# Log-weight rows of an mLSTM broadcast by DMA instead of TensorE transposes, with new token splits and buffer alignment

## The diff under test

The rows are stored once to two DRAM tensors, and every unit's rows are loaded into all partitions by a DMA that ScalarE issues one iteration ahead, into a buffer `Gt` of three slots instead of two. The exponentials and the mask read `Gt` in SBUF. `log_weights` and the column copies that fed it are gone, `k_transposes` moves to the head of the iteration, and `d_exp` goes ahead of `g_exp`. The three sub-blocks are 368, 368 and 352 tokens wide instead of 364, 364 and 360, and the large buffers start at multiples of 64 bytes instead of 32.

```diff
-SUBS = [(0, 364), (364, 364), (728, 360)]
+SUBS = [(0, 368), (368, 368), (736, 352)]
...
-        off += (size + 31) // 32 * 32
+        off += (size + 63) // 64 * 64
...
-    Gt = sb("Gt", [P, 2, MH, P], F32, n)
+    Gt = sb("Gt", [P, 3, MH, P], F32, n)
...
+        sp.dma_start(r_rows, re_).then_inc(s("rrow_st"), 16)
+        sp.dma_start(gl_rows, r_gl[:, T_P:T]).then_inc(s("rrow_st"), 16)
...
-        def log_weights(u):
-            c, off, n = unit_tokens(u)
-            wait(pe, "kw_done", u)
-            if u == 0:
-                wait(pe, "ko_evac", 1)
-                for h in range(MH):
-                    nc.tensor.transpose(ps[:, 0, 256 + h * n:256 + (h + 1) * n], glc[:, h:h + 1].broadcast_to([n, P]), ident[0:n, 0:n])
-            for h in range(MH):
-                last = nc.tensor.transpose(ps[0:n, 0, h * n:(h + 1) * n], r1c[0:n, c, h:h + 1].broadcast_to([n, n]), ident[0:n, 0:n])
-            last.then_inc(s("r1_done"), 1)
...
         def k_transposes(u):
             _, off, n = unit_tokens(u)
-            wait(pe, "mask_done", u + 1)
+            wait(pe, "kw_done", u)
+            if u == 0:
+                wait(pe, "ko_evac", 1)
...
+        def load_log_weights(u):
+            _, off, n = unit_tokens(u)
+            sem = s(f"r_ld{u % 3}")
...
+            wait(act, "qg_done", u - 2)
+            wait(act, "st_done", u - 3)
+            if u == 3:
+                wait(act, "dec_done", 1)
+            nc.scalar.dma_start(Gt[:, u % 3, :, :], r_rows[:, off:off + P].unsqueeze(0).broadcast_to([P, MH, P])).then_inc(sem, 16)
...
         for it in range(S_P4 - S_P3):
+            if it + 1 <= NC:
+                load_log_weights(it + 1)
             if it <= NC:
+                d_exp(it)
                 g_exp(it)
...
         def mask_weights(u):
             _, _, n = unit_tokens(u)
-            wait(dve, "g_done", u + 1)
+            dve.wait_ge(s(f"r_ld{u % 3}"), 32 if u == 0 else 16 * (u // 3 + (2 if u % 3 == 0 else 1)))
             wait(dve, "kw_done", u)
             m = causal if u else causal_s
-            TT(DT[0:n, :, 0:n], ps[0:n, 0, 0:MH * n].rearrange("p (h t) -> p h t", h=MH),
-               m[:].unsqueeze(1).broadcast_to([n, MH, n]), ALU.min).then_inc(s("mask_done"), 1)
+            r1 = Gt[:, u % 3, :, :] if u else Gt[0:T_S, 0, 2:4, :].rearrange("p a (h t) -> p (a h) t", t=T_S)
+            TT(DT[0:n, :, 0:n], r1, m[:].unsqueeze(1).broadcast_to([n, MH, n]), ALU.min).then_inc(s("mask_done"), 1)
```

More of the change, by code:

```diff
@@ L143, in build @@
     causal_s = small("causal_s", [T_S, T_S])
-    r1c = small("r1c", [P, NTILE, MH])
     r2c = small("r2c", [P, NTILE, MH])
     enm = small("enm", [P, NTILE, MH])
-    glc = small("glc", [T_S, MH])
     mpb = small("mpb", [P, NC, MH])
@@ L202, in build @@
     n = GI
-    Gt = sb("Gt", [P, 2, MH, P], F32, n)
[L204 to L213, removed]
+    Gt = sb("Gt", [P, 3, MH, P], F32, n)
+    DT = sb("DT", [P, MH, P], F32, n + 6144)
+    SD = sb("SD", [P, MH, P], F32, n + 8192)
+    kw = sb("kw", [P, MH, P], F32, n + 10240)
+    hs = sb("hs", [P, MH, P], F32, n + 12288)
+    Cst = sb("Cst", [P, MH, W1], F32, n + 14336)
+    Cs = sb("Cs", [P, DEC_B, W1], F32, n + 16416)
+    vmk = sb("vmk", [T_S, 2, W1], F32, n + 20544)
+    kws = sb("kws", [T_S, MH, P], F32, n + 21600)
+    SDs = sb("SDs", [T_S, MH, T_S], F32, n + 23648)
+    ITs = sb("ITs", [P, MH, W1], F32, n + 24672)
+    r_rows = nc.dram_tensor("r_rows", (MH, T), F32, kind="Internal").ap()
+    gl_rows = nc.dram_tensor("gl_rows", (MH, T_S), F32, kind="Internal").ap()
     hden = small("hden", [P, 4])
@@ L227, in build @@
     sg_za = sb("sg_za", [P, 2, T], F32, Fr + 32768)
-    sg = sb("sg", [P, 2, 364], F32, Fr + 32768 + 8 * T)
-    assert Fr + 32768 + 8 * T + 8 * 364 <= end
+    sg = sb("sg", [P, 2, 368], F32, Fr + 32768 + 8 * T)
+    assert Fr + 32768 + 8 * T + 8 * 368 <= end
     o_hl_s = sb("o_hl_s", [P, KT, 2, T_S], F32R, B + 12288)
@@ L729, in _ @@
             if it <= NC:
-                log_weights(it)
+                k_transposes(it)
             if 3 <= it <= NC + 1:
@@ L748, in _ @@
                 sample_round(it - 1)
-            if it <= NC:
-                k_transposes(it)
             project(10)
@@ L904, in _ @@
                 last.then_inc(s("cols_done"), 1)
+        def load_log_weights(u):
+            _, off, n = unit_tokens(u)
+            sem = s(f"r_ld{u % 3}")
+            if u == 0:
+                wait(act, "scored", N_ATT)
+                wait(act, "pv_done", N_ATT)
+                act.wait_ge(s("v_out"), 32)
+                act.wait_ge(s("att_ld"), 64)
+                act.wait_ge(s("rrow_st"), 32)
+                nc.scalar.dma_start(Gt[:, 0, 0:2, :].rearrange("p a (h t) -> p (a h) t", t=T_S),
+                                    gl_rows.unsqueeze(0).broadcast_to([P, MH, T_S])).then_inc(sem, 16)
+                nc.scalar.dma_start(Gt[0:T_S, 0, 2:4, :].rearrange("p a (h t) -> p (a h) t", t=T_S),
+                                    r_rows[:, T_P:T].unsqueeze(0).broadcast_to([T_S, MH, T_S])).then_inc(sem, 16)
+                return
+            wait(act, "qg_done", u - 2)
[3 more added lines that the diff above has]
+            nc.scalar.dma_start(Gt[:, u % 3, :, :], r_rows[:, off:off + P].unsqueeze(0).broadcast_to([P, MH, P])).then_inc(sem, 16)
         def exps(u):
@@ L943, in _ @@
                 A_(k_out[0:T_S, 1, :], ps[0:T_S, 0, P:2 * P], ACT.Copy).then_inc(s("ko_evac"), 1)
+            if it == N_ATT + 2 + 1:
+                load_log_weights(0)
             evac(S_P2 + it)
@@ L948, in g_exp @@
             c, _, n = unit_tokens(u)
-            wait(act, "r1_done", u + 1)
-            wait(act, "st_done", u - 2)
+            wait(act, "mask_done", u + 1)
             if u == 0:
-                act.wait_ge(s("v_out"), 32)
-                act.wait_ge(s("att_ld"), 64)
-                A_(Gt[:, 0, 0:2, :].rearrange("p h t -> p (h t)"), ps[:, 0, 256:512], ACT.Exp).then_inc(s("g_done"), 1)
-            else:
-                if u == 2:
-                    wait(act, "qg_done", 1)
-                    wait(act, "dec_done", 1)
+                A_(Gt[:, 0, 0:2, :], Gt[:, 0, 0:2, :], ACT.Exp).then_inc(s("g_done"), 1)
+            else:
                 for h in range(MH):
-                    last = A_(Gt[:, u % 2, h, :], ps[:, 0, h * P:(h + 1) * P], ACT.Exp, bias=mpb[:, c, h:h + 1])
+                    last = A_(Gt[:, u % 3, h, :], Gt[:, u % 3, h, :], ACT.Exp, bias=mpb[:, c, h:h + 1])
                 last.then_inc(s("g_done"), 1)
@@ L1001, in _ @@
                 A_(ITs[:, it // 2, :], ps[:, 4, IT0:IT0 + W1], ACT.Copy, scale=inter_msk[:, 0:1]).then_inc(s("it_evac"), 1)
-            if it <= NC:
-                d_exp(it)
             if it <= NC:
@@ L1177, in _ @@
         wait(dve, "cols_ps", 1)
[L1178 to L1181, removed]
+        for cs, n in COL_GROUPS:
+            CP(r2c[0:n, cs, :], row_cols(1, cs, n))
         CP(mpb[:], ps[:, 2, 0:NC * MH].rearrange("p (c h) -> p c h", h=MH)).then_inc(s("cols_dve"), 1)
@@ L1253, in q_gate @@
             wait(dve, "s_done", u + 1)
-            g = Gt[:, u % 2, :, :] if u else Gt[:, 0, 0:2, :].rearrange("p a (h t) -> p (a h) t", t=T_S)
+            g = Gt[:, u % 3, :, :] if u else Gt[:, 0, 0:2, :].rearrange("p a (h t) -> p (a h) t", t=T_S)
             q = qmT[:, :, off:off + n]
@@ L1270, in state @@
             for h in range(MH):
-                last = STT(out=Cst[:, h, :], in0=Cst[:, h, :], scalar=Gt[:, u % 2, h, P - 1:P],
+                last = STT(out=Cst[:, h, :], in0=Cst[:, h, :], scalar=Gt[:, u % 3, h, P - 1:P],
                            in1=ps[:, 4 + h // 2, (h % 2) * W1:(h % 2 + 1) * W1], op0=ALU.mult, op1=ALU.add)
@@ L1342, in _ @@
         for it in range(S_P4 - S_P3):
+            if it <= NC:
+                mask_weights(it)
             if it >= 3:
@@ L1348, in _ @@
                 h_denominator(done)
-            if it <= NC:
-                mask_weights(it)
             if 2 <= it <= NC + 1:
```

## The computation

```python
proj = xn @ w_in
...
b = jnp.cumsum(fc, axis=-1)
m_t = jnp.maximum(b + m[..., None], b + lax.cummax(ic - b, axis=ic.ndim - 1))
logD = b[..., :, None] - b[..., None, :] + ic[..., None, :] - m_t[..., :, None]
Dm = jnp.exp(jnp.where(causal, logD, -jnp.inf))
S = jnp.einsum('bhtd,bhsd->bhts', qc, kc) * Dm
g = jnp.exp(b + m[..., None] - m_t)
```

## The kernel as it stood

| what | before |
|---|---|
| median of three runs | 597.65 us (597.61 to 597.74) |
| the profiled execution, its time | 597.64 us |
| its span | 595.8 us |
| TensorE matmul busy | 578.6 us (97%) |
| TensorE in the chain of work that ended last | 97% |
| VectorE, ScalarE, GpSimd busy | 250.5, 213.6, 143.5 us |
| load of 128 KB of state in the mLSTM stage, issue to landing | 2.3 us |

### Profiler output for the unedited kernel

The page is one execution under the profiler, slowest core; times in us unless marked ns, Lnnn a source line. Parts: engine busy times, 40 slices in busy tenths (PEclk is TensorE's granted clock), DMA queues, the critical chain, the costliest instruction groups (busy, mean ns, idle before and its releaser), DMA issues.

```text
span 595.8 us, 9068 instructions
## 1 busy us (share of the span) xinstructions
PE 578.6 (97%) x3650; PEld 529.0 (89%) x3650; DVE 250.5 (42%) x470; ACT 213.6 (36%) x566; POOL 143.5 (24%) x147
## 2 busy tenths in 40 slices
PE   2999999999999999999999999999999999999996
PEld 2999999999988888889998989989999998888874
DVE  3753216700555555530056657525514436132323
ACT  3343123131465455452264546334322315021011
POOL 3410021231343443241203131116612221010001
PEclk9999999999999999999999999999999999999999
DMA  8431007121110110112103111121112324044231
GB/s 301 146 116 37 1 3 252 53 76 57 36 35 2 36 37 1 35 37 78 36 19 90 54 54 54 38 106 37 61 47 70 107 72 143 34 139 145 70 124 53
DMA packets 23346, 43.08 MB, mean 72 GB/s; under 512 B 3253, under 2 KB 14773, under 8 KB 23161
## 3 DMA queue, kind: packets, MB, share of 16 engines
q1 hardware_dynamic: 23304, 42.51, 21.3%
HBM read 35.47 MB, written 8.01 MB: 73 GB/s over the span
## 4 chain that ended last, share of the span: by engine, by line
PE 97%; DMA 1%; POOL 0%; DVE 0%; SPq 0%; ACT 0%; issue 0%; DVEq 0%; POOLq 0%; ACTq 0%
PE ps L523 51%; PE ps L462 8%; PE ps L464 8%; PE ps L463 8%; PE ps L571 3%; PE ps L609 3%; PE ps L591 2%; PE ps L678 1%; DMA wt_raw<-in_w_tok 1%; PE ps L656 1%; PE ps L690 1%; PE ps L482 1%; PE ps L680 1%; PE ps L466 1%; PE ps L467 1%; PE ps L663 1%
## 5 line engine op out<-in xcount | busy, mean ns | idle before, releaser
L523 PE MATMUL ps<-x_hl,w_hi 128*128 128x364 f32 (+1 forms) x1200 | 302.6, 332 | 0.5 <-ACT qaT L865 0.5
L523 PEld LDWEIGHTS ps<-x_hl,w_hi 128*128 128x128 f32 x1200 | 210.9, 188 | 8.7 <-issue 7.0
L523 PE MATMUL ps<-x_hl,w_lo 128*128 128x364 f32 (+1 forms) x600 | 197.9, 330 | 0.0
L523 PEld LDWEIGHTS ps<-x_hl,w_lo 128*128 128x128 f32 x600 | 112.8, 188 | 0.1
L314 POOL TENSOR_TENSOR w_lo<-w_raw,w_hi 128x1024 fp32r<-128x1024 f32 x14 | 34.9, 2494 | 88.5 <-ACT w_hi L842 88.5
L913 ACT ACTIVATE prob<-prob,nmx 128x256 f32<-128x256 f32 (+1 forms) x64 | 30.9, 484 | 51.4 <-DVE sd L1209 51.4
L1486 POOL TENSOR_TENSOR prob<-prob,rden 128x1024 f32<-128x1024 f32 (+1 forms) x16 | 28.7, 1792 | 73.3 <-DVE rden L1215 73.3
L462 PE MATMUL ps<-wt_hi,x_hl 128*128 128x324 f32 x128 | 41.9, 327 | 1.6 <-POOL wt_lo L1464 1.6
L464 PE MATMUL ps<-wt_hi,x_hl 128*128 128x324 f32 x128 | 41.0, 320 | 0.0
L463 PE MATMUL ps<-wt_lo,x_hl 128*128 128x324 f32 x128 | 40.8, 319 | 0.0
L1536 POOL TENSOR_TENSOR qmT<-qmT,sg 128x364 f32<-128x364 f32 (+1 forms) x24 | 24.9, 1038 | 58.9 <-DVE sg L1389 36.8
(11 more groups left out here) (226 smaller groups left out, 873.0 us busy)
## 6 DMA issues: line engine op xcount, KB each, us to landing
w_raw<-in_w_in_tiles SPq DMA_DIRECT2D x25, 512.0 KB, 3.4
x_raw<-in_x_prompt SPq DMA_DIRECT2D x8, 512.0 KB, 3.9
w_raw<-in_w_out_tiles SPq DMA_DIRECT2D x8, 512.0 KB, 3.2
x_res<-in_x_prompt SPq DMA_DIRECT2D x8, 512.0 KB, 4.3
out_y_prompt<-y_out SPq DMA_DIRECT2D x7, 512.0 KB, 2.9
wt_raw<-in_w_tok SPq DMA_DIRECT2D x4, 648.0 KB, 10.5
Cs<-in_state_C SPq DMA_DIRECT2D x16, 128.0 KB, 2.3
out_C_sample<-Cs SPq DMA_DIRECT2D x16, 128.0 KB, 1.9
```

The costliest lines, as they stand in the source:

```text
L523: last = mm(ps[:, 6 + sub % 2, 0:w], wt, xt, start=(at_ == 0), stop=(at_ == 23))
```

## Timing with the edit

Change in run time: -0.47%.

The changed kernel took 594.82 us (median of four runs, 594.51 to 595.08) against 597.63 us before: a ratio of 0.9953, with a 95% interval of 0.9936 to 0.9970. It is 2.8 us faster. 590.6 us was forecast, with a range of 587.0 to 594.2 us, so the measured time lies just outside it.

A forecast was written before the change was run, and what follows sets the result against it. TensorE was taken to bound the kernel from end to end, with 97% of the chain. Transposes, widths and alignment summed to 597.65 - 4.2 - 1.5 - 1.4 = 590.6 us, between 587.0 and 594.2 us.

The forecast's parts named there:

- TensorE bounds the kernel, so the removed transposes count in full: 4.2 us saved.: Log-weight transposes on TensorE's chain: eight groups of 0.44 us and two of about 0.37 us go, taken as 4.2 us saved.
- The loads replace the transposes and land in time.: Row loads issued about 10 us ahead: a 128 KB load landed in 2.3 us, so 256 KB should be in time.
- The key transposes lose a wait.: Key transposes on TensorE: they lose a wait; no separate size was given.
- The cost of a width goes in steps.: Sub-block matmuls: if 368 columns stay on the same step and 352 fall one lower, up to 4 us saved.
- 1.5 us: Saving taken for the new sub-block widths, with 4 us if cost goes in steps and nothing if flat by chance.
- the 7 ns of the bound: Most that each of the 600 narrow matmuls, at 352 columns, could save; 4 us together.
- The rival on the slow side: 368 columns cost 7 ns more in 1,200 matmuls, 8.4 us: about 602 us; chance of slower by over 0.2%: 0.06.
- The alignment saves 1.4 us.: Output projection's 512-column matmuls: 396 ns from the odd-32-byte buffer, 389 ns from the 64-aligned; three groups may save 1.4 us.

## Looking back

### Why the prediction was wrong

**TensorE bounds the kernel, so the removed transposes count in full: 4.2 us saved.** This term of the sum is the step that failed. The forecast said itself that other engines count only if they make TensorE wait, and then looked for such a wait at the new loads alone. The log-weight transposes took 0.44 us per prompt chunk in the chain, about 4.3 us in all; the mLSTM stage became 1.1 us shorter. **The main cause of the small gain is a loop over the compute engines that now makes TensorE wait ahead of five of the nine groups of transposes of h:** numerator on TensorE, squares on ScalarE, mean square on VectorE, an inverse root on GpSimd, three wide operations on VectorE, and the next numerator. In every second iteration VectorE also evacuates a sample product of TensorE ahead of the mean square, and there the loop had only 0.34 to 0.36 us of slack, less than the 0.44 us taken out; in the others it had 1.4 to 1.5 us. TensorE's idle time ahead of the transposes of h rose from 0.2 to 2.1 us, and four more of these groups paid 0.19 us to start again, 2.7 us in all. When the squares and the mean square alone were moved forward in the orders of ScalarE and VectorE, with all of the change kept, that idle time was 0.0, the stage took 96.70 us instead of 100.04, and the kernel 591.17 us instead of 594.82. So the transposes' time was there to be had, and the loop took it back. A further few tenths are not assigned to anything by these runs.

**The loads replace the transposes and land in time.** That was right: 256 KB landed in 3.3 us, issued an iteration of about 10 us ahead. But the change also put both of ScalarE's groups of exponentials, 2.4 us, ahead of the squares, where one had stood. With only the squares moved ahead of them, the idle time fell from 2.1 to 1.2 us and the kernel took 594.21 us, so this order was part of the loss; the rest came from VectorE's evacuation of the sample product ahead of the mean square, which the kernel before had too, behind its slack.

**The key transposes lose a wait.** Their group went from 0.59 to 0.44 us, but nothing was won by it: the ten projection matmuls that now stand behind the same four matmuls on 32 partitions went from about 1.66 us to 1.86 (with the old widths) and 1.90 us (at 368 columns). The cost went to what comes next behind those four.

**The cost of a width goes in steps.** Right in kind: 368 columns cost nearly what 364 do, and 352 cost less. The widths alone on the kernel before gave 1.9 us (1.1 to 2.6). That 1.5 us came so near is in part luck: it was a middle between nothing and 4 us, and the 7 ns of the bound had no row behind them. At 352 columns 24 matmuls of the attention stage took 4.00 us, against 4.13 to 4.20 us at 360 and 364, some 8 ns less for each matmul than at 4.19 us. At 368 the first sub-block took 4.20 and the second 4.24, so the wide ones were not quite free, and in the mLSTM stage the widths gave nothing. The rival on the slow side, a full step up at 368 columns and 602 us, did not come.

**The alignment saves 1.4 us.** This term failed too. In the kernel before, the 512-column matmuls took 396 ns from one buffer and 389 ns from the other, and only the second one started at a multiple of 64 bytes. With both at such multiples they took 395 and 390 ns, so the difference stayed, and the output projection took 95.91 us after 95.97. The alignment does not make the difference; what does is open.

Put together, against the forecast's 4.2 + 1.5 + 1.4 = 7.1 us: the widths gave about 1.9, the DMA rows and the alignment about 0.7 instead of 5.6 (the changed kernel with the old widths took 596.70 us against 597.43), and 2.8 us were measured for the whole.

### What to carry to other kernels

When one engine makes 97% of the chain, still look up how late the others are: for every wait of that engine in the stretch, take the end of what it waits for and the time at which the engine gets there. The difference is the most that can be taken out of the engine per turn before the other side binds. Look at every turn, as they differ: here it was 0.34 to 0.36 us in one half of them and 1.4 to 1.5 us in the other, and each gave up 0.44 us. The page "Perfetto Trace Analysis" of the Trainium skill, in its section on optimization strategy, asks for the gaps on the contended engine and for the semaphores behind them. This trace agrees in part: of the 2.1 us of gaps in the changed kernel the profile put 0.5 us down to the operation that ends the loop, and the rest was found by setting the timelines of the engines beside each other. In engines that work in order, put what feeds such a loop first and what has slack behind it: two moved operations were worth more here (3.6 us) than the whole change had given, though only because the change had made room for them: before it TensorE idled for 0.19 us in this stage.

### What the runs showed that was not expected

- The price of a projection matmul is flat from 360 to 364 columns and drops at 352. Where no attention matmuls stand between the sub-blocks, 24 of them took 4.00 us at 364, 3.99 us at 360 and 4.01 us at 368 (the first sub-block of the changed kernel), but 3.81 us at 352 (93.84 to 97.65 us there), 159 ns each. The page "TensorE: Matmul & The Clock Gate" of the Trainium skill, section "Back-to-back issue gap", states for a matmul on its own, at the full clock, a gap that grows with every column plus about 2.5 ns, and says that in a stream of weight loads and matmuls this makes too much where there are many columns. This trace, at a granted clock of 1.00, does not agree: in such a stream it has 167 ns at 364 columns where the rule makes 154, and no growth from 360 to 364. The measurement decides.
- After matmuls on 32 partitions, the next group on the whole array costs about 0.15 to 0.2 us more. Before the change, key transposes paid it, as the chain shows:

```profile
365.82 0.63 PE ps L714 x4
366.45 0.59 PE ps L663 x4
367.04 1.66 PE ps L523 x10
```

  In the changed kernel the ten projection matmuls pay it, and the key transposes are at 0.44 us:

```profile
363.75 0.63 PE ps L707 x4
364.39 1.90 PE ps L525 x10
366.28 0.44 PE ps L656 x4
```

- The first projection matmul started at 83.40 to 85.22 us in the profiled executions, though the edits of the experiments lie behind that point, apart from the widths and the buffers' addresses. What moves it is open. Differences of a microsecond between single profiles are for this reason read by the pieces of the table and not by the spans.
